# A two-phase feed-forward with another order of products, and its lower halves of token differences made elsewhere

## What was changed

Products 1 and 3 of each fast tile change places, with their operands, their banks and the order in which GpSimd makes the weight sums. The token differences are made from whole values (high plus low) instead of from the halves, in 8 operations for 10, and earlier; the residuals in front of them and their stores are also earlier. The low halves of the last four differences go from VectorE to GpSimd. In the fast tiles ScalarE runs the previous tile's second shift and SiLU behind the first copies of the next tile. Work for the first steps of the down product is put earlier. Between the two token groups ScalarE copies the four finished token tiles from PSUM into SBUF (y_copy), and the normalisation reads that copy.

The diff, without a few lines of placement:

```diff
                     store(f)
-                    if f == 2:
+                    if f == 1:
                         for k in range(KT):
                             sp.wait_ge(s["res_ready"], KT * 2 * l + k + 1)
                             sp.dma_start(r_mid[k], y_chan[:, k, 0:LAT]).then_inc(s["r_stored"], 16)
+                    if f == 2:
                         load_up(0)
...
                     pool.tensor_tensor(two, one, a11, ALU.subtract).then_inc(s["sum_done"], 1)
-                    low(1, one)
+                    low(1, a12)
                     pool.wait_ge(s["sum_done"], 4 * i + 2)
-                    pool.wait_ge(s["op_ready"], 7 * i + 2)
-                    pool.tensor_tensor(one, a11, a21, ALU.subtract).then_inc(s["sum_done"], 1)
                     low(2, two)
                     pool.wait_ge(s["op_ready"], 7 * i + 3)
                     pool.tensor_tensor(two, a12, two, ALU.subtract).then_inc(s["sum_done"], 1)
-                    low(3, a12)
+                    if i == 0:
+                        pool.wait_ge(s["t_ready"], 12)
+                        for k in range(4):
+                            pool.wait_ge(s["t_split_hi"], 13 + k)
+                            pool.tensor_tensor(h_lo[:, k, HALF:LAT], t_one[:, k], h_hi[:, k, HALF:LAT].bitcast(F32), ALU.subtract)\
+                                .then_inc(s["t_ready"], 1)
+                    low(3, one)
+                    pool.wait_ge(s["op_ready"], 7 * i + 4)
+                    pool.tensor_tensor(one, a11, a21, ALU.subtract).then_inc(s["sum_done"], 1)
                     pool.wait_ge(s["sum_done"], 4 * i + 4)
                     low(4, one)
...
             def fast_up(l):
-                def product(i, j, bank, x_hi, x_lo, begins=True):
+                def product(i, j, bank, x_hi, x_lo, begins=True, made=None):
                     n = 7 * i + j
                     hi, lo = up_ops[n % 4][:, 0], up_ops[n % 4][:, 1]
                     wait((s["op_ready"], n + 1))
                     for k in range(KT // 2):
+                        if made:
+                            wait((s["t_ready"], made + k + 1))
                         for pass_, (w, a) in enumerate(((hi, x_hi), (hi, x_lo), (lo, x_hi))):
                             last = pe.matmul(psum[:, bank, :], w[:, P * k:P * k + P], a[:, k],
                                              start=begins and k == 0 and pass_ == 0,
...
                     product(i, 0, x_bank(i), *tokens(low, 0))
+                    wait((s["u_done"], 3 * (i - 1) + 1) if i else freed("F", l, fast_f - 1, 0))
+                    product(i, 1, Y_BANK, *tokens(high, 0))
+                    wait((s["snap_done"], 4 * i + 1))
+                    if i == 0:
+                        wait((s["t_ready"], 12))
+                    product(i, 2, x_bank(i), t2_hi, t2_lo, begins=False)
                     if i:
                         wait((s["u_done"], 3 * (i - 1) + 3))
-                    else:
-                        wait(freed("F", l, fast_f - 1, 0))
-                        wait((s["t_ready"], 16))
-                    product(i, 1, Z_BANK, *tokens(low, 1))
-                    wait((s["snap_done"], 4 * i + 1))
-                    product(i, 2, x_bank(i), t2_hi, t2_lo, begins=False)
-                    wait((s["u_done"], 3 * (i - 1) + 1) if i else None)
-                    product(i, 3, Y_BANK, *tokens(high, 0))
+                    product(i, 3, Z_BANK, *tokens(low, 1), made=None if i else 12)
+                    wait((s["snap_done"], 4 * i + 2))
+                    product(i, 4, x_bank(i), t3_hi, t3_lo, begins=False)
                     wait((s["snap_done"], 4 * i + 3))
-                    product(i, 4, x_bank(i), t3_hi, t3_lo, begins=False)
                     product(i, 5, Z_BANK, *tokens(high, 1), begins=False)
                     wait((s["u_done"], 3 * i + 2))
...
                 key = ("y", i)
-                y = final(i)
+                y = y_copy[:, i] if i < 4 else final(i)
                 if i == 0:
                     dve.wait_ge(s["ln_landed"], 32)
-                dve.wait_ge(s["y_full"], i + 1)
+                if i < 4:
+                    dve.wait_ge(s["y_freed"], i + 1)
+                else:
+                    dve.wait_ge(s["y_full"], i + 1)
...
             def phase_post():
-                for n in range(2, 2 * FT):
+                for n in range(3, 2 * FT):
                     if n == FT + 3:
-                        for i in range(3):
+                        for i in range(2):
                             last_norm(i)
-                    if n == FT + 4:
-                        last_norm(3)
+                    if n in (FT + 5, FT + 6):
+                        last_norm(n - FT - 3)
                     gate_weights(n)
                     low_tokens(n)
...
-                    tt(two, two, lo[:, up, then], ALU.add, whole=True)
+                    def whole(out_, row, cols):
+                        return dve.tensor_tensor(out_, h_hi[:, row, cols].bitcast(F32), h_lo[:, row, cols].bitcast(F32), ALU.add)
+
+                    if k:
+                        dve.wait_ge(s["t_ready"], 3 * k)
+                    also(whole(three, down, then))
+                    also(whole(t_scratch[:], down, first))
+                    also(whole(two, up, then))
+                    step(whole(four, up, first))
+                    step(dve.tensor_tensor(one, three, t_scratch[:], ALU.subtract))
+                    say("t_whole", dve.tensor_tensor(three, two, three, ALU.subtract))
+                    dve.wait_ge(s["t_whole"], 3 * k + 1)
+                    say("t_whole", dve.tensor_tensor(two, two, one, ALU.subtract))
                     dve.wait_ge(s["t_whole"], 3 * k + 2)
-                    tt(four, hi[:, up, first], two, ALU.subtract)
-                    tt(four, four, lo[:, up, first], ALU.add, whole=True)
-                    for n, (whole, t_hi, t_lo) in enumerate(((three, t3_hi, t3_lo), (two, t2_hi, t2_lo), (four, t4_hi, t4_lo))):
+                    say("t_whole", dve.tensor_tensor(four, four, two, ALU.subtract))
+                    for n, (made, t_hi, t_lo) in enumerate(((three, t3_hi, t3_lo), (two, t2_hi, t2_lo), (four, t4_hi, t4_lo))):
                         dve.wait_ge(s["t_split_hi"], 3 * k + n + 1)
-                        dve.wait_ge(s["t_whole"], 3 * k + n + 1)
-                        say("t_ready", dve.tensor_tensor(t_lo[:, k], whole, t_hi[:, k].bitcast(F32), ALU.subtract))
...
                 def joined(i, n):
                     if n == 0:
-                        dve.wait_ge(s["prod_done"], 7 * i + 4)
+                        dve.wait_ge(s["prod_done"], 7 * i + 2)
                         ins = dve.tensor_tensor(up_u[:, 0, 0:HALF], psum[:, Y_BANK, :], taken[:, 0], ALU.add)
                     elif n == 1:
                         dve.wait_ge(s["prod_done"], 7 * i + 5)
-                        ins = dve.tensor_tensor(up_u[:, 1, HALF:LAT], psum[:, x_bank(i), :], taken[:, 1], ALU.add)
+                        ins = dve.tensor_tensor(up_u[:, 1, HALF:LAT], psum[:, x_bank(i), :], taken[:, 2], ALU.add)
                     else:
...
                         conv(1, half)
                     gated(1)
+                    for k in range(4):
+                        residual(k)
                     conv(2, 0)
-                    for k in range(3):
+                    for k in range(4, 8):
                         residual(k)
                     conv(2, 1)
                     gated(2)
-                    for k in range(3, 6):
-                        residual(k)
+                    dve.wait_ge(s["r_stored"], 2 * 16 * KT)
+                    differences(0)
                     conv(3, 0)
-                    for k in range(6, 8):
-                        residual(k)
                     conv(3, 1)
                     gated(3)
-                    dve.wait_ge(s["r_stored"], 2 * 16 * KT)
-                    differences(0)
+                    differences(1)
                     conv(4, 0)
-                    differences(1)
+                    differences(2)
                     conv(4, 1)
                     gated(4)
-                    differences(2)
-                    conv(5, 0)
                     differences(3)
-                    last_differences()
-                    conv(5, 1)
+                    for half in range(2):
+                        conv(5, half)
                     gated(5)
                     for i in range(N_FAST):
                         f = fast_f + i
                             gated(f - 1)
                         if i == N_FAST - 1:
                             gate_weights(0)
+                        if i == 0:
+                            dve.wait_ge(s["t_ready"], 16)
                         for n in range(3):
-                            dve.wait_ge(s["snap_done"], 4 * i + (1, 2, 3)[n])
+                            dve.wait_ge(s["snap_done"], 4 * i + (1, 3, 3)[n])
```

(104 more changed lines are left out.)

## The computation

```python
def conv_ffn(h, w_up, conv_w, conv_b, w_down):        # D_FF = 2816, CONV_W = 3
    u = h @ w_up
    up = jnp.pad(u, ((0, 0), (CONV_W // 2, CONV_W // 2), (0, 0)))
    u = sum(up[:, j:j + T] * conv_w[j] for j in range(CONV_W)) + conv_b
    gate, val = jnp.split(u, 2, axis=-1)
    return (jax.nn.silu(gate) * val) @ w_down
...
x = layer_norm(DEEPNORM_ALPHA * x + mod[5] * f, ln2_g[l], ln2_b[l])
```

## The kernel as it stood

| what | before |
|---|---|
| time, median of 3 runs | 3634.22 us (3628.09 to 3634.85) |
| profiled execution, its own time | 3634.22 us |
| its span in the profile | 3632.4 us |
| TensorE busy | 3404.0 us, 94% of the span |
| VectorE busy | 1758.7 us, 48% |
| ScalarE busy | 1195.3 us, 33% |
| GpSimd busy | 1181.7 us, 33% |
| mean granted clock of TensorE | 0.979 of full speed |

### Profiler output for the unedited kernel

One profiled execution on the slowest core, in us unless ns is written; L12 is line 12 of the kernel. 1 busy time (PEld: TensorE's weight loads), 2 busy tenths in 40 slices (PEclk: granted clock), 3 DMA queues, 4 the chain that ended last, 5 costly groups with the idle time before them and its releaser, 6 DMA issues. The chain is left out here.

```text
span 3632.4 us, 57974 instructions
## 1 busy us (share of the span) xinstructions
PE 3404.0 (94%) x24535; PEld 2799.2 (77%) x24535; DVE 1758.7 (48%) x2801; ACT 1195.3 (33%) x1743; POOL 1181.7 (33%) x522
## 2 busy tenths in 40 slices
PE   7999999979999999999999899999979997998998
PEld 6777778867778888888887677788867676777877
DVE  4333563066266344333346633562085785556454
ACT  4334564124332111111113333573242334444322
POOL 2221101302233333333333222102214437886432
PEclk9999999999999999999999899999989999999999
DMA  5111002262211111111111111001152122223443
GB/s 195 29 23 30 1 2 65 82 195 53 58 35 35 41 35 35 41 35 41 35 41 65 26 24 48 1 2 36 57 172 82 46 99 64 87 70 118 168 140 114
DMA packets 288117, 229.46 MB, mean 63 GB/s; under 512 B 47068, under 2 KB 257908, under 8 KB 287860
## 3 DMA queue, kind: packets, MB, share of 16 engines
q1 hardware_dynamic: 286704, 225.28, 20.1%
q10 hardware_dynamic: 1156, 0.48, 0.0%
HBM read 201.60 MB, written 24.12 MB: 62 GB/s over the span
## 5 line engine op out<-in xcount | busy, mean ns | idle before, releaser
L1333 PE MATMUL psum<-h_hi,w_split 128*128 128x512 f32 (+1 forms) x4992 | 1186.6, 367 | 22.8 <-DVEq L766 6.2
L1027 POOL TENSOR_SCALAR w_split<-w_raw 128x1024 fp32r<-128x1024 f32 x142 | 403.1, 2839 | 2059.5 <-PE psum L1333 1322.6
L1333 PEld LDWEIGHTS psum<-h_hi,w_split 128*128 128x128 f32 x4992 | 847.7, 188 | 198.0 <-issue 28.4
L1333 PE MATMUL psum<-h_lo,w_split 128*128 128x512 f32 (+1 forms) x2496 | 650.9, 364 | 0.0
L1333 PEld LDWEIGHTS psum<-h_lo,w_split 128*128 128x128 f32 x2496 | 425.3, 189 | 78.5
L2762 DVE SCALAR_TENSOR_TENSOR f_t<-psum,vec,f_t 128x1023 f32<-128x1023 f32 x194 | 170.3, 916 | 397.1 <-ACT f_t L3493 395.1
L1029 POOL TENSOR_TENSOR w_split<-w_raw,w_split 128x1024 fp32r<-128x1024 f32 x142 | 349.6, 2462 | 11.8
L3493 ACT ACTIVATE f_t<-psum,vec 128x1280 f32<-128x1280 f32 (+1 forms) x53 | 73.2, 1380 | 529.4 <-PE psum L1333 516.3
L1333 PE MATMUL psum<-f_hi,w_split 128*128 128x512 f32 (+1 forms) x1056 | 239.8, 357 | 1.5 <-DVE f_t L2762 1.5
L1333 PEld LDWEIGHTS psum<-f_hi,w_split 128*128 128x128 f32 x1056 | 176.1, 188 | 36.3 <-issue 5.7
L2620 DVE SCALAR_TENSOR_TENSOR y_chan<-psum,mods,y_chan 128x1024 f32<-128x1024 f32 (+1 forms) x176 | 146.4, 877 | 97.7 <-PE psum L1333 97.5
(11 more groups left out here) (360 smaller groups left out, 5402.7 us busy)
## 6 DMA issues: line engine op xcount, KB each, us to landing
ada_late<-in_w_ada_dram SPq DMA_DIRECT2D x32, 1024.0 KB, 7.1
w_raw<-in_w_up_dram SPq DMA_DIRECT2D x56, 512.0 KB, 3.8
w_raw<-in_w_in_dram SPq DMA_DIRECT2D x42, 512.0 KB, 3.8
w_raw<-in_w_down_dram SPq DMA_DIRECT2D x40, 512.0 KB, 3.7
up_raw<-in_w_up_dram SPq DMA_DIRECT2D x32, 512.0 KB, 5.2
f_raw<-f_mid SPq DMA_DIRECT2D x44, 256.0 KB, 3.8
l_raw<-in_w_down_dram SPq DMA_DIRECT2D x17, 512.0 KB, 3.5
ada<-in_w_ada_dram SPq DMA_DIRECT2D x4, 2048.0 KB, 16.5
```

Source lines behind the costliest of these rows:

```text
L1027: pool.tensor_scalar(w_hi[:, n % 2], w_raw[:, n % 2], 1.0, None, ALU.mult).then_inc(s["w_hi_done"], 1)
L1333: last = pe.matmul(columns(key, t0, t0 + tn), weight, a[:, k, t0:t0 + tn], start=(k == order[0] and j == 0), stop=(closes and k == order[- ...
```

## Timing with the edit

The edit saved 1.1% of the run time.

The changed kernel takes 3589.62 us (median of 4 runs, 3587.77 to 3595.96) against 3631.71 us before (4 runs). The ratio is 0.9888, 95% interval 0.987 to 0.9905. The profiled execution took 3590.86 us.

A forecast was written before the change was run, and what follows sets the result against it. TensorE was taken to bound the stretch from 2600 us to the end, its idle time having few owners. Terms 21 + 13 + 7 + 3 + 5 - 4 = 45 us gave 3589 us, 8 times in 10 within 3576 to 3608.

The forecast's parts named there:

- four waits of TensorE: From 2600 us to the end: fast tiles 21.4 us, first and second products 14.4, between token groups 7.7, down-product entry 6.0.
- Fast tiles: Sixteen fast tiles: third product's wait for ScalarE's copy of the first, 21.4 us over 15 tiles; about 21 us come back.
- each bank copied out gets a whole product of slack: Fast tiles: with the SiLU moved behind the next tile's first copy, copies have this slack; about 21 us come back.
- its way to the slower side: Fast tiles: fifth operand's later GpSimd sum holds ScalarE's queue, each tile waits 4 us, not 1.4; 3652 us; slower, chance 0.03.
- Start of the fast products: First product's 11.2 us wait and second's 3.2 us: about 13 of these 14.4 us should go.
- VectorE's denser work: Before the fast products: VectorE's denser work may cost TensorE 4 us.
- three reasons for closing the gap: Ahead of the fast products: fewer difference operations, earlier start, last low halves on GpSimd remove about 13 of 14.4 us.
- Change of token groups: Between the two token groups: the 7.7 us behind the normalisation should go, since ScalarE copies the banks out; counted as 7.
- clock: Clock of 0.82 in the 24 us after the first gap should stay full without the gaps: about 5 us.
- Entry into the down product: Entry into the down product: the 6.0 us wait comes back only in part, counted as 3 us.
- the fourth weight tile: Down-product entry: still issued behind the residual reloads, some 7 us after the last product; only 3 of 6.0 us come back.

## Afterwards

### Why the prediction was right, and which of its terms were not

The forecast was 3589 us and 3589.62 us were measured, with the mechanism named: four waits of TensorE in the last quarter of the program, all caused by the order of work on other engines. The main cause of the measured 42 us is that other engines now release TensorE earlier, in three parts of 10 to 13 us, each shown by undoing it alone: the earlier residuals and differences, the later place of ScalarE's shift and SiLU, and ScalarE's copies out of the banks. With the residuals and differences put back in their old order the kernel took 3601.21 us; with ScalarE's shift and SiLU put back, 3599.88 us; with the normalisation reading PSUM again, 3602.54 us; each is above all runs of the changed kernel (at most 3595.96 us). The three together make 34.8 us; the other 7 us were not undone alone. Part of them is seen in the fast products, which with shift and SiLU put back still took 6.1 us less than before (331.5 against 337.6), without the second product's wait and the low clock ahead. But the sum came out by errors that nearly cancel, so how close it came (0.6 us) is luck.

- **Fast tiles, forecast 21 us, measured 9.1.** With shift and SiLU put back alone the fast products took 331.5 us, with the change 322.4. The step that failed is "each bank copied out gets a whole product of slack". The copy of the third product had the slack, but ScalarE was not free: it stood 4.6 us before the fifth operand's sum from GpSimd, and then ran shift and SiLU (2.3 us) ahead of the copy. The prediction had this very wait as its way to the slower side, priced at 4 us a tile; it was 0.9 us. With that operand moved behind shift and SiLU the fast products took 305.4 us and the kernel 3573.06 us: the whole stop was worth 26.1 us (331.5 less 305.4), of which the change took a third. The Trainium skill, Perfetto Trace Analysis, section Optimization Strategy, says that the same gap repeating can mean too few buffers; here the gap came from the order of one engine's queue, and moving one call removed it with the buffers unchanged.
- **Start of the fast products, forecast 13 us less 4 for VectorE's denser work.** The first product's wait of 11.2 us went whole, of the second's 3.2 us all but a 0.8 us wait before a later product, and the denser work cost nothing: TensorE's waits in the plain tiles fell from 8.9 to 6.9 us. The prediction gave three reasons for closing the gap (fewer operations, an earlier start, low halves on GpSimd), and only the earlier start was needed. With the old formula and the last low halves on VectorE, but the new order, the kernel took 3590.87 us and no gap came back; with the old order and the new formula a gap of 6.7 us did. That is less than the 11.2 us of before, so something else in the change shortens the gap where the order leaves it open; what it is was not run apart.
- **Change of token groups, forecast 7 us; clock, forecast 5 us.** TensorE's 7.7 us wait behind the normalisation went, and the stretch gained 12.4 us. Most of the other 4.7 us are the clock, 0.68 of full speed behind the old gap and 1.00 now: about 18 matmuls behind that gap started 0.43 us apart instead of 0.23, an estimated 3.6 us. The rest, about 1 us, is not explained by any run. In the fast products the clock gave some 3.7 us by subtraction (15.2 less 9.1 for the tiles and 2.4 for the second product's wait). So the clock's term was 7 to 8.4 us and not 5: the prediction counted only the first gap's share.
- **Entry into the down product, forecast 3 us, measured 1.3.** That most of it is given back was right, the reason was not. The prediction blamed the fourth weight tile, issued behind the residual reloads. That wait was 0.8 us, and it went when the reloads were moved behind two weight tiles. The new 3.1 us stand before the third tile and stayed: the timeline has the multiplication of that tile by its gate row on VectorE directly behind the last two convolutions. They stood ahead of it before the change too. No run put that multiplication ahead of them, so the remedy is not shown.

By term: 12 us too much for the fast tiles and about 2 for the entry, against some 7 too little for the start with VectorE's work (9 forecast, 14.0 and 2.4 measured) and some 4 for the change of groups with the clock (12 forecast, 12.4 and 3.7 measured).

### What to carry to other kernels

Before counting a wait as gone, walk the whole in-order queue of the engine that ends it: a copy with a full product of slack is late if the call ahead of it waits for a third engine. Put work that is ready (here shift and SiLU) inside such a wait, not behind it; that one moved call was worth some 16 us more. And where a change gives several reasons for closing a gap, undo them one by one: here order did it alone, and the saved operations counted for nothing beside it.

### What the runs showed of the hardware

A short stop of TensorE cost more here than its matmul row says. In the fast tiles of the changed kernel the row of weight loads waited longer, in the same places:

```profile
PEld psum L1848 <- ACT taken L2997: 17.4, 14, 1.3
```

The matmul row has 11.5 us; 17.0 us came back when the stops were removed, so the weight-load row was the better estimate. It was so for the longer stops too: with shift and SiLU put back the rows have 27.7 and 21.3 us, and the fast products were 26.1 us longer than without the stops.

GpSimd's and VectorE's two-input operations took longer side by side. Three rows of the timeline of one fast tile of the changed kernel:

```profile
3101.64 1.29 POOL L1065 TENSOR_TENSOR up_op<-up_sums,up_op 128x512 fp32r<-128x512 f32 x1 [0.87 <-ACT up_op L2997]
3104.18 2.33 POOL L1065 TENSOR_TENSOR up_op<-up_sums,up_op 128x512 fp32r<-128x512 f32 x1 [1.24 <-ACT up_op L2997]
...
3105.38 2.21 DVE L2795 TENSOR_TENSOR f_t<-f_t 128x1024 f32<-128x1024 f32 x1
```

The same GpSimd subtraction takes 1.29 us with VectorE all but idle and 2.33 us beside its convolution and gate (the product of gate and value), and the gate, which took 1.23 us in most plain tiles, takes 2.21 us. The Trainium skill, SBUF — State Buffer, section Who interferes with whom, states that a VectorE instruction with two SBUF inputs contends with a GpSimd instruction that reads SBUF; the traces agree.

The clock fell behind stops of several microseconds: the first matmuls behind the 6.67 us gap, which came back with the old order of the differences, took up to 765 ns against 389 ns, and behind the old stops between the token groups (4.76 and 2.97 us) the granted clock stood at 0.50 (3490 to 3498 us), the lower of its two levels (1.2 GHz). It stayed at 1.00, the upper level (2.4 GHz), through stops of 0.9 us in 14 of the fast tiles.
